# Expert products with 128 instead of 96 stationary columns

**Trace summary.** How to read it: one execution, slowest core, us unless ns; L and a number is a source line. 1 busy time by engine, 2 the same in 40 slices (tenths; PEclk the granted TensorE clock), 3 DMA queues, 4 the chain that set the end, 5 groups by cost and what they waited for, 6 DMA issues and landing times.

```text
span 1608.6 us, 29931 instructions
## 1 busy us (share of the span) xinstructions
PE 1549.9 (96%) x11012; PEld 1219.7 (76%) x11012; DVE 1251.7 (78%) x1520; ACT 1062.2 (66%) x1444; POOL 0.2 (0%) x4
## 2 busy tenths in 40 slices
PE   7998979999999899999999999999999999999997
PEld 6878869999989787677777777777777777777774
DVE  6875356665556756989989989989989989989985
ACT  5764345444454548777777777777777777777774
POOL 0000000000000000000000000000000000000000
PEclk9999999999999999999999999999999999999998
DMA  8003023545443242999999999999999999999993
GB/s 350 7 1 121 4 81 131 195 185 194 166 162 147 79 142 96 364 377 353 366 376 353 366 375 353 366 376 353 365 367 361 367 376 354 367 376 352 367 375 110
DMA packets 100924, 425.44 MB, mean 264 GB/s; under 512 B 8160, under 2 KB 8160, under 8 KB 95344
## 3 DMA queue, kind: packets, MB, share of 16 engines
q1 hardware_dynamic: 100848, 424.38, 70.3%
HBM read 423.30 MB, written 1.05 MB: 264 GB/s over the span
## 4 chain that ended last, share of the span: by engine, by line
PE 61%; DVE 1%; ACT 1%; issue 0%; DVEq 0%; ACTq 0%
PE bank L158 20%; PE bank L156 19%; PE bank L157 19%; PE bank L1937 1%; PE bank L1957 1%; PE bank L1887 1%; DVE w_low L153 1%; ACT w_high L150 0%; PE bank L2212 0%; ACT xn L2239 0%; DVE x_tok_low L2101 0%; ACT scratch L2241 0%; DVE xn L2190 0%; ACT xT L2064 0%; DVE bank L2178 0%
## 5 line engine op out<-in xcount | busy, mean ns | idle before, releaser
L153 DVE TENSOR_TENSOR w_low<-ring,w_high 128x1024 fp32r<-128x1024 f32 x801 | 932.1, 1217 | 44.0 <-ACT w_high L150 43.8
L150 ACT ACTIVATE w_high<-ring 128x1024 fp32r<-128x1024 f32 x801 | 800.0, 1049 | 70.2 <-PE bank L158 53.6
L156 PE MATMUL bank<-w_high,slots_high 128*96 128x512 f32 x448 | 179.6, 401 | 0.0
L156 PE MATMUL bank<-w_high,more_slots_high 128*96 128x512 f32 x448 | 179.5, 401 | 0.0
L156 PE MATMUL bank<-w_high,turned_high 128*96 128x512 f32 x448 | 175.0, 391 | 2.1 <-DVE turned_low L153 1.8
L158 PE MATMUL bank<-w_high,more_slots_low 128*96 128x512 f32 x448 | 176.8, 395 | 0.0
L158 PE MATMUL bank<-w_high,slots_low 128*96 128x512 f32 x448 | 176.8, 395 | 0.0
L158 PE MATMUL bank<-w_high,turned_low 128*96 128x512 f32 x448 | 176.6, 394 | 0.0
L157 PE MATMUL bank<-w_low,turned_high 128*96 128x512 f32 x448 | 175.8, 392 | 0.0
L157 PE MATMUL bank<-w_low,slots_high 128*96 128x512 f32 x448 | 175.4, 391 | 0.0
L157 PE MATMUL bank<-w_low,more_slots_high 128*96 128x512 f32 x448 | 175.4, 391 | 0.0
(11 more groups left out here) (351 smaller groups left out, 2405.6 us busy)
## 6 DMA issues: line engine op xcount, KB each, us to landing
ring<-in_w_moe SPq DMA_DIRECT2D x224, 1024.0 KB, 5.5
ring<-in_w_moe SPq DMA_DIRECT2D x224, 512.0 KB, 5.2
ring<-in_w_ffn SPq DMA_DIRECT2D x22, 1536.0 KB, 6.6
ring<-in_w_in SPq DMA_DIRECT2D x15, 1536.0 KB, 6.9
ring<-in_w_out SPq DMA_DIRECT2D x6, 1536.0 KB, 7.2
scratch<-in_x SPq DMA_DIRECT2D x2, 512.0 KB, 4.1
out_y<-xn SPq DMA_DIRECT2D x4, 256.0 KB, 2.7
const<-in_const SPq DMA_DIRECT2D x1, 948.0 KB, 12.9
```

The lines of the kernel that those rows point to most:

```text
L150: return nc.scalar.activation(dst, src, ACT.Copy)
L153: return nc.vector.tensor_tensor(dst, src, high.bitcast(f32), sub)
L156: nc.tensor.matmul(out, left[0], right[0], start=start, stop=False, **flags)
```

**Timings so far.**

| | before |
|---|---|
| time, median of 3 runs | 1611.35 us (1609.31 to 1612.29) |
| span of the profiled execution | 1608.6 us |
| mean granted TensorE clock in it | 0.991 |
| TensorE (PE) busy | 1549.9 us, 96% |
| weight loads (PEld) busy | 1219.7 us, 76% |
| VectorE (DVE) busy | 1251.7 us, 78% |
| ScalarE (ACT) busy | 1062.2 us, 66% |
| chain that ended last | PE 61% of the span; L156, L157, L158 together 58% |
| one group of expert products, 128\*96 by 128x512 | x448, nine such groups, mean record 391 to 401 ns |
| weight load of an expert product, 128 x 96 | 161 to 162 ns |
| weight load of a dense-layer product, 128 x 128 | 192 ns |

**Reference program.**

```python
D_MODEL = 1024; SEQ = 256; N_EXPERTS = 8; TOP_K = 2; D_FF_EXPERT = 3584

def moe_swiglu(h, router, w_gate, w_up, w_down):
    ...
    logits = (hf @ router).astype(jnp.float32)
    top_val, top_idx = lax.top_k(logits, TOP_K)
    gates = jax.nn.softmax(top_val, axis=-1)
    ...
    def expert_block(inp):
        x_blk, e = inp
        return (jax.nn.silu(x_blk @ w_gate[e]) * (x_blk @ w_up[e])) @ w_down[e]

    yb = lax.map(expert_block, (xb, blk_exp)).reshape(P, D)
    y = jnp.zeros((T, D), h.dtype).at[row_tok].add((yb * row_gate[:, None]).astype(h.dtype))
    return y.reshape(Bn, S, D)
```

**Change tried.** The stationary operand of each expert product is read 128 columns wide. For the slots that is `kt * CAP` to `kt * CAP + 128`: the 96 slots of a k-tile and 32 columns of the next k-tile, or of a strip of zeros behind the last one. `turned` is laid out with 128 columns for each half, of which the last 32 are zeros. The products write 128 rows of PSUM; everything that reads PSUM still reads 96. The tiles behind move to make room, and VectorE clears the strips once.

```diff
+        WIDE = KT * CAP + P - CAP
+        y_split = parts("y", (11328, 11328 + D), [D])
+        slots_wide = [parts("slots", (9216, 9216 + WIDE), [WIDE]), parts("more_slots", (13376, 13376 + WIDE), [WIDE])]
+        slots_of = [tuple(v[:, 0:KT * CAP].rearrange("p (k c) -> p k c", k=KT) for v in pair) for pair in slots_wide]
...
+        turned_wide = parts("turned", (9216 + 2 * WIDE, 9216 + 2 * WIDE + 2 * P), [2, P])
+        turned_split = tuple(v[:, :, 0:CAP] for v in turned_wide)
...
-                    last = split_product(ps[4 + f // 2 % 2][0:CAP, :].rearrange("p (a n) -> p a n", a=2), (slots_of[b][0][:, kt], slots_of[b][1][:, kt]),
+                    last = split_product(two(4 + f // 2 % 2), tuple(v[:, kt * CAP:kt * CAP + P] for v in slots_wide[b]),
                                          (w[0][:, k], w[1][:, k]), kt == 0, kt == KT - 1)
...
-                    last = split_product(ps[n][0:CAP, :], (turned_split[0][:, t % 2], turned_split[1][:, t % 2]),
+                    last = split_product(ps[n][:, :], (turned_wide[0][:, t % 2], turned_wide[1][:, t % 2]),
                                    (w[0][:, n * 512:(n + 1) * 512], w[1][:, n * 512:(n + 1) * 512]), first, False, skip_group_check=True)
...
             else:
+                for half in range(2):
+                    for home in slots_wide:
+                        nc.vector.memset(home[half][:, KT * CAP:].bitcast(f32), 0.0)
+                    nc.vector.memset(turned_wide[half][:, :, CAP:].bitcast(f32), 0.0)
                 nc.vector.memset(area(misc + 176, 1), 0.0).then_inc(down_e_done, 1)
```

More of the change, by code:

```diff
@@ L1799, in program @@
         silu_e, hidden_e = area(7168, 2, P), area(7168 + 2 * P, 2, P)
-        y_split = parts("y", (11136, 11136 + D), [D])
-        slots_of = [parts("slots", (9216, 9216 + KT * CAP), [KT, CAP]), parts("more_slots", (13184, 13184 + KT * CAP), [KT, CAP])]
+        WIDE = KT * CAP + P - CAP
+        y_split = parts("y", (11328, 11328 + D), [D])
+        slots_wide = [parts("slots", (9216, 9216 + WIDE), [WIDE]), parts("more_slots", (13376, 13376 + WIDE), [WIDE])]
+        slots_of = [tuple(v[:, 0:KT * CAP].rearrange("p (k c) -> p k c", k=KT) for v in pair) for pair in slots_wide]
         slot_weight = area(misc + 184, E)
-        turned_split = parts("turned", (9216 + 2 * KT * CAP, 9216 + (2 * KT + 2) * CAP), [2, CAP])
+        turned_wide = parts("turned", (9216 + 2 * WIDE, 9216 + 2 * WIDE + 2 * P), [2, P])
+        turned_split = tuple(v[:, :, 0:CAP] for v in turned_wide)
         back_flat = back.rearrange("p a b -> p (a b)")
@@ L1811, in program @@
         TURNS = FET // RING - 1
-        weight_split = nc.alloc_sbuf_tensor_at("weight_split", [P, TT, E, 2], f32r, offset=TOP - 4 * (N_SCRATCH - 14912))
-        ident_split = nc.alloc_sbuf_tensor_at("ident_split", [P, P], f32r, offset=TOP - 4 * (N_SCRATCH - 14944))
+        weight_split = nc.alloc_sbuf_tensor_at("weight_split", [P, TT, E, 2], f32r, offset=TOP - 4 * (N_SCRATCH - 14976))
+        ident_split = nc.alloc_sbuf_tensor_at("ident_split", [P, P], f32r, offset=TOP - 4 * (N_SCRATCH - 15008))
         stored = sem("stored")
@@ L2033, in step @@
                     act.wait_ge(turned_e, e * (FET // 2) + i * (RING // 2) + (tiles0 // 2 + f // 2 + 1))
-                    high_part(turned_split[0][:, :], ps[4 + f // 2 % 2][:, 0:2 * CAP].rearrange("p (a n) -> p a n", a=2)).then_inc(turned_high, 1)
+                    high_part(turned_split[0], ps[4 + f // 2 % 2][:, 0:2 * CAP].rearrange("p (a n) -> p a n", a=2)).then_inc(turned_high, 1)
                 if summed is not None:
@@ L2141, in step @@
                     dve.wait_ge(turned_high, double)
-                    low_part(turned_split[1][:, :], ps[4 + f // 2 % 2][:, 0:2 * CAP].rearrange("p (a n) -> p a n", a=2), turned_split[0][:, :])\
+                    low_part(turned_split[1], ps[4 + f // 2 % 2][:, 0:2 * CAP].rearrange("p (a n) -> p a n", a=2), turned_split[0])\
                         .then_inc(turned_ready, 1)
```

**Forecast.** TensorE was taken to bound the kernel from about 626 us on; 2.6 to 4.6 ns saved on each of 4,032 expert products, taken as 15 us off 1611.35, gave 1596 us, range 1588 to 1608.

**After the run.** The edit hardly moved the run time (+0.45%).

| | before | after |
|---|---|---|
| time, median | 1611.38 us (1609.31 to 1614.75, 6 runs) | 1619.26 us (1616.88 to 1621.48, 6 runs) |
| span of the profiled execution | 1608.6 us | 1617.7 us |
| mean granted TensorE clock in it | 0.991 | 0.995 |

The kernel after is slower by 7.9 us, half a per cent: ratio 1.0045, 95% interval 1.0033 to 1.0057. The first fence has two lines of the page of the kernel after, the second its windows (columns as in the earlier trace rows), the third its timeline of TensorE for one pair.

The account below looks back on a forecast made before the run.

Parts of the forecast that it names:

- What bounds the stage: From about 626 us to the end, TensorE sets the pace; VectorE 90% busy, ScalarE 77% and DMA at 363 GB/s wait.
- The spacing at 128 columns: 4,032 expert products: start-to-start spacing falls from 231.2 to 226.6 to 228.6 ns, saving 10 to 19 us in all.
- The new places in memory: The other placing in memory, with memory fills and six short clears: below 1 us.
- The load behind a transpose: One expert's pair of blocks: 36 products fill it at one spacing but for two transposes; no extra wait was counted.
- The rival of the prediction: Expert products: weight-load time grows with columns, 18 to 24 ns, 6 ns x 4,032, making 1635 us; chance of slower 0.06.

**Why the prediction was wrong.**

**The main cause.** The change makes the stationary operand of every expert product 128 columns wide, but leaves it at starts that are mostly no multiples of 128 words (512 bytes) from the start of the kernel's scratch memory. From such starts the products of 128 columns come 232.4 ns apart, 1.2 ns more than the 96-column ones of before; from starts at multiples of 128 words they come 227.4 ns apart. So the gain that was forecast for each product did not come, and a cost behind the short transposes, told below, made about half of the 7.9 us that were lost. A kernel that did the same work, 128 columns wide, from blocks of 128 columns took 1602.2 us; the same blocks moved by 32 to 96 words took 1619.6 us, and the kernel after the change 1619.3 us. The weight-load records were 187 or 188 ns in all three. With data instead of zeros in the extra columns the blocks took 1600.8 us, so it is not the data of the next block that cost the time.

**What bounds the stage: right.** The prediction said that TensorE sets the pace from 626 us on and that ScalarE, VectorE and the DMA follow. After the change TensorE was busy without a break at a granted clock of 1.00, did 1332 matmuls in 300 us for 1345, and the loads fell from 363 to 360 GB/s. When the products got faster, with blocks of 128 columns, the others kept up: 1359 matmuls and 368 GB/s. VectorE and the loads, which the prediction had weighed as limits of the gain, did not hold it back.

**The spacing at 128 columns: the step that failed.** The prediction took 226.6 to 228.6 ns from products of the kernel before that have 128 stationary columns, those of the dense layer (256 moving columns, 13 ns over the streaming time) and those that add an expert's rows to the sums (15 ns over). Streaming time is here an estimate, one cycle of the 2.4 GHz clock for each moving column, 213.3 ns for 512: the dense layer's products with 256 columns are 120.0 ns apart and the ones with 512 from blocks of 128 columns 227.4 ns, so 256 more columns took 107.4 ns, 0.42 ns each. The prediction took the 13 to 15 ns as a price of the width. But both kinds of product read stationary windows that start at multiples of 128 words, which the prediction did not look at. The expert products do not, and their 128 columns came at 232.4 ns, 19 ns over 213.3. From starts at such multiples they came at 227.4 ns, inside the range that was forecast: the price was that of another placing. So a gain of 2.6 to 4.6 ns for each product was forecast, and a loss of 1.2 ns came. From starts at multiples of 128 words the width does gain: with the same starts, 96 columns took 230.0 ns and 1607.1 us, 128 columns 227.4 ns and 1602.2 us. Even so that kernel gained 9 us over the one before and not the 15 that were forecast; 3.4 us of the difference are the term behind the transposes, told below.

**The new places in memory: small by themselves.** They and the clears had been put below 1 us. With the new places and 96 columns the kernel took 1612.7 us, 1.3 us over before (0.5 to 3.2 us by the interval of the ratio), so the term by itself was small, a little over what had been said. But the place decides what the 128 columns cost: moving the blocks alone was worth 17 us.

**The load behind a transpose: a term left out.** The prediction let the 36 products of a pair of blocks fill it at one spacing but for its two short transposes. From the first transpose to the second product it took 0.40 us with 96 columns and 0.43 us with 128, wherever the blocks started; the transposes take 0.11 us of that, so the second product came 0.29 or 0.32 us behind the first, not 0.23. It was 0.43 us when only the slots were 128 wide and 0.40 us when only the turned rows were, and the product behind the transposes is one of the slots. The reading is that the weight load of the product behind so short a matmul is not hidden; the profile does not show the wait itself. In 112 pairs the 0.03 us are 3.4 us of the 7.9 us lost, and the other 4.5 us are 34 starts a pair at 1.2 ns; by the means over 103 pairs of each trace the parts are 4.0 and 4.1 us. The record of a weight load grew from 161 or 162 to 187 or 188 ns, 27 ns. The Trainium skill, page "TensorE: Matmul & The Clock Gate", section "LDWEIGHTS (loading the stationary operand)", puts a load at the number of columns / 1.2 in ns; an estimate by it is that 128 columns take 27 ns more than 96. The records agree with that difference, though not with the lengths by themselves, which are longer.

**The rival of the prediction.** It said that the weight load grows with the columns and makes each product 6 ns longer, 1635 us. The direction was that of the result, but not the mechanism: with equal starts the wider products are closer together, and only behind the transposes does the load show. The same page of the Trainium skill, section "Weight-path perf modes — Fast Weight Load (FWL) and DoubleRow", says that the fast weight load is on for 128 weights of a type that is not FP32, and that reading the weights 32 bits at a time is no win for fp32. The products here are fp32r, 32 bits wide as well. The load records are longer at 128 columns, 188 ns for 161, so they show no faster load; only the spacing from starts at multiples of 128 words is shorter, by 2.6 ns. Whether the hardware took that path in any of these kernels the profiles do not show.

**What stays open.** Why a start matters is not known from these runs. The scratch memory itself does not begin at a multiple of 512 bytes, so it may be the distance to the moving operand, which starts at a multiple of 128 words of the same memory, and not the address; moving everything together was not tried. The kernel with shifted blocks also moved the expert's rows that are added to the sums, but only 64 products read them, and the loss stands in the spacing of the expert products themselves. Which of the starts weighs most was not taken apart. The widths do not add: over 96 columns everywhere at the same places, 128 columns for the slots alone cost 3.1 us, for the turned rows alone they gave 1.9 us back, for both they cost 6.6 us. And the start of a window by itself does not set the spacing. All turned rows of the kernel after start 64 words over a multiple of 128; with only them 128 wide, the middle four of the six distances in the first group of turned-row products of a pair were 227 ns, as from the multiples, while the six of the second group were 231.5 ns on average, and with the slots 128 wide too the same four were 232 ns (means over 103 pairs).

**What to carry to other kernels.**

A spacing read off one group of matmuls is a price for its placing as well as for its shape: before it is carried over, compare where the stationary windows start. Where TensorE bounds a long run of products, try blocks of 128 words that also start at multiples of 128 words in the memory that holds the moving operand; here they gave 9 us of 1611 with the wider operand, and 4 us with the old one. Equal distances alone are not enough: blocks 128 words apart but shifted by 32 to 96 words took 1619.6 us. Count the product behind a short matmul by itself: here it cost 0.03 us more each time with 128 columns than with 96.

**What the runs showed of the hardware.**

- Products of fp32r with 512 moving columns at the full clock: 227.4 ns apart with 128 stationary columns and 230.0 ns with 96 when all stationary windows start at multiples of 512 bytes from the start of the scratch memory, 232.4 to 232.6 ns with 128 when they do not (one pair each).
- A shift of the stationary operands by 128 to 384 bytes (and of the rows added to the sums by 256) moved the whole kernel from 1602.2 to 1619.6 us, 1.1%, while the weight-load records stayed at 188 ns and TensorE's busy share in the expert stage at 100%. The distance between starts (227.4 to 232.6 ns) and the number of matmuls in 300 us (1359 to 1332) show it.
- Behind two transposes of 96 columns, the second product started 0.29 us after the first with 96 stationary columns and 0.32 us with 128; in the even run the distance is 0.23 us.
